# Product-key routing: the second selection reads 80 staircase sums, and two leading expert pairs move behind it

### What is the reference?

```python
def peer_ffn(x, w_q, sub_keys, u, v):
    q = (x @ w_q).reshape(b, s, PEER_HEADS, 2, PEER_DQ // 2)
    sc = jnp.einsum('bshcd,hcnd->bshcn', q, sub_keys)
    s1, i1 = lax.top_k(sc[..., 0, :], 16)
    s2, i2 = lax.top_k(sc[..., 1, :], 16)
    cand = (s1[..., :, None] + s2[..., None, :]).reshape(b, s, 8, 256)
    cidx = (i1[..., :, None] * 128 + i2[..., None, :]).reshape(b, s, 8, 256)
    top_s, pos = lax.top_k(cand, 16)
    eidx = jnp.take_along_axis(cidx, pos, axis=-1)
    gate = jax.nn.softmax(top_s, axis=-1)
    hid = gelu(x . u[eidx]);  out = sum(gate * hid * v[eidx])
```

### Which lines change?

The second selection no longer reads all 256 sums of a head but 80, written in five strips of 16: rank 0 with 16 partners, rank 1 with 16, ranks 2 and 3 with 8 each, 4 to 7 with 4 each, 8 to 15 with 2 each. The position found in the strips is decoded to the two ranks by shifts. In the order of the pairs, 11 of the 17 leading pairs now stand before TensorE's wait for the routing, not 13; one stands behind the transposes as before, and five, not three, between the first blocks of `spread`. ScalarE and GpSimd follow this order; GpSimd splits pairs 0 to 13 before its first block product (0 to 14 before the change), and three pairs, not two, between the blocks.

```diff
--- before.py
+++ after.py
@@ -69,6 +69,8 @@
 SLOTS = S_PLEG + N_PLEG
 
 
+STAIR = 5
+CANDS = STAIR * TOPK
 PAIRS = NKEYS // 2
 QUARTERS = 4
 QI = NKEYS // QUARTERS
@@ -76,6 +78,7 @@
 TB = 16
 NB = SEQ // TB
 LEAD = QP + 1
+EARLY = QP - 8
 assert NB == QP
 
 
@@ -138,6 +141,7 @@
 A_W = A_GL + 2 * 512
 ARENA = A_W + 512
 A_RT = A_B
+assert A_RT + 4768 <= ARENA
 assert A_PT + 3 * 384 <= ARENA and A_P + 4 * 384 <= A_TMP
 
 
@@ -267,7 +271,7 @@
         xn = ar(A_XN, T, D)
         pqT = ar(A_PQ, HC, SEQ)
         sc = ar(A_SC, T, HC, NKEYS)
-        cand = ar(A_CAND, T, PH, TOPK * TOPK)
+        cand = ar(A_CAND, T, PH, CANDS)
         Bh = ar(A_B, TB * P).bitcast(BF16).rearrange("p (a b c) -> p a b c", a=2, b=TB)
         Eh = ar(A_E, TB * QI).bitcast(BF16).rearrange("p (a b c) -> p a b c", a=2, b=TB)
         Ah = ar(A_A, 3 * TB * QI).bitcast(BF16).rearrange("p (a k b c) -> p a k b c", a=2, k=3, b=TB)
@@ -282,7 +286,8 @@
         i16b = ar(A_RT + 1024, T * HC * TOPK // 2).bitcast(BF16)
         c16 = ar(A_RT + 1536, T, PH, TOPK)
         p16 = ar(A_RT + 1792, T, PH, TOPK).bitcast(U32)
-        ab16 = ar(A_RT + 2048, 2, T, PH * TOPK).bitcast(U32)
+        ab16 = ar(A_RT + 2048, 2, T * PH * TOPK).bitcast(U32)
+        step16 = ar(A_RT + 4000, 3, T * PH * TOPK).bitcast(U32)
         ranks2 = ar(A_RT + 2560, 2 * T * PH * TOPK).bitcast(BF16).rearrange("p (c n b) -> p c n b", c=2, b=2)
         rout = ar(A_RT + 3072, 3, T, PH * TOPK)
         gden = ar(A_RT + 3840, 2, T, PH)
@@ -684,10 +689,11 @@
                 scores(3)
                 for k in range(1, 4):
                     hidden(0, k, 4)
-                with pe.Fori(1, QP // 4 - 1) as i:
+                with pe.Fori(1, EARLY // 4) as i:
                     for k in range(4):
                         hidden(i, k, 4)
-                hidden(0, QP - 4)
+                for p in range(EARLY, EARLY + 3):
+                    hidden(0, p)
 
                 for b in range(4):
                     pe.matmul(bank(b, 512), zeros, finite, start=True, stop=False, skip_group_check=True)
@@ -698,12 +704,12 @@
                     for t in range(T):
                         ins = pe.transpose(bank(6 + k // 2, P, at=(k % 2) * SEQ + t * P), rout[:, k, t, :], ident)
                 ins.then_inc(rout_ps, 1)
-                hidden(0, QP - 3)
+                hidden(0, EARLY + 3)
                 pe.wait_ge(rout_dve, L + 1)
                 for n in range(NB):
                     spread(q0 + n, n % 2, n)
-                    if n in (1, 3, 5):
-                        hidden(0, QP - 2 + n // 2)
+                    if n % 2 and n < 2 * (LEAD - EARLY - 4):
+                        hidden(0, EARLY + 4 + n // 2)
 
                 with pe.Fori(0, QP // 4) as i:
                     for k in range(4):
@@ -904,17 +910,18 @@
                 high(L, u_slot(2))
                 scores_out(3)
                 lead(0, range(1, 4))
-                with act.Fori(1, QP // 4 - 1) as i:
+                with act.Fori(1, EARLY // 4) as i:
                     lead(i, range(4))
+                lead(EARLY // 4, range(2))
                 act.wait_ge(ge_in, L + 1)
                 act.activation(c16, c16, ACT.Exp).then_inc(ge_ok, 1)
-                lead(QP // 4 - 1, range(2))
+                lead(EARLY // 4, range(2, 4))
                 act.wait_ge(rout_dve, L + 1)
                 for n in range(NB):
                     gates_out(0, 0, n)
-                    if n in (1, 3):
-                        lead(QP // 4 - 1, (2 + n // 2,))
-                    elif n == 5:
+                    if n % 2 and n < 2 * (QP - EARLY - 4):
+                        lead(EARLY // 4 + 1 + n // 8, (n // 2 % 4,))
+                    elif n == 2 * (QP - EARLY - 4) + 1:
                         gelu(0, QP)
 
 
@@ -1007,18 +1014,18 @@
                 for n in REST:
                     if S_OUT + 1 < n < S_EXP:
                         low(L, n)
-                with pool.Fori(0, QP // 4 - 1) as i:
+                with pool.Fori(0, EARLY // 4) as i:
                     for k in range(4):
                         low(L, u_slot(k), i)
-                for p in range(QP - 4, QP - 1):
+                for p in range(EARLY, EARLY + 6):
                     low(L, u_slot(p))
                 for n in range(NB):
 
                     pool.wait_ge(e_ok, L * QUARTERS * NB + n + 1)
                     pool.tensor_tensor(Ah[:, n % 2, 2, :, :], Eh[:, n % 2, :, :],
                                        last(g3[:, 2, n * TB:(n + 1) * TB, 0], QI), ALU.mult).then_inc(a3_ok, 1)
-                    if n in (1, 3):
-                        low(L, u_slot(QP - 1 + n // 2))
+                    if n % 2 and EARLY + 6 + n // 2 < LEAD:
+                        low(L, u_slot(EARLY + 6 + n // 2))
                 with pool.Fori(0, QP // 4) as i:
                     for k in range(4):
                         low_half(pool, L, v_slot(k), i, 1, vlo2_ok)
@@ -1344,10 +1351,14 @@
                     m = range(4 * g, 4 * g + 4)
                     best16([v16[:, t, j, :] for j in m], [i16[:, t, j, :] for j in m], [sc[:, t, j, :] for j in m])
 
-                for t in range(T):
-                    c4 = cand[:, t, :, :].rearrange("p h (a b) -> p h a b", a=TOPK)
-                    vv = v16[:, t, :, :].rearrange("p (h c) k -> p h c k", c=2)
-                    step(dve.tensor_tensor(c4, last(vv[:, :, 0, :], TOPK), mid(vv[:, :, 1, :], 2, TOPK), ALU.add))
+                first, second = (v16.rearrange("p t (h c) k -> p (t h) c k", c=2)[:, :, c, :] for c in range(2))
+                flat = cand.rearrange("p t h n -> p (t h) n")
+                n_ = T * PH
+                for k in range(STAIR):
+                    rows_, width = max(1, 1 << k >> 1), TOPK >> max(0, k - 1)
+                    a = first[:, :, 0:1] if k == 0 else first[:, :, rows_:2 * rows_]
+                    out_ = flat[:, :, k * TOPK:(k + 1) * TOPK].rearrange("p n (a b) -> p n a b", b=width)
+                    step(dve.tensor_tensor(out_, last(a, width), mid(second[:, :, 0:width], 2, rows_), ALU.add))
                 settle()
                 for t in range(T):
                     m = range(PH)
@@ -1355,12 +1366,24 @@
 
                 step(dve.tensor_copy(gden[:, 0, :, :], c16[:, :, :, 0]))
 
-                step(dve.tensor_scalar(ab16[:, 0, :, :], p16.rearrange("p t h k -> p t (h k)"), 4, None, ALU.logical_shift_right))
-                step(dve.tensor_scalar(ab16[:, 1, :, :], p16.rearrange("p t h k -> p t (h k)"), 15, None, ALU.bitwise_and))
+                pos_ = p16.rearrange("p t h k -> p (t h k)")
+                shift, scaled, used_ = (step16[:, k, :] for k in range(3))
+                step(dve.tensor_scalar(shift, pos_, 4, 7, ALU.logical_shift_right, ALU.bitwise_xor))
+                step(dve.tensor_scalar(scaled, pos_, 15, 16, ALU.bitwise_and, ALU.bitwise_or))
                 step(dve.tensor_copy(i16b, i16.rearrange("p t m k -> p (t m k)")))
                 settle()
                 dve.tensor_tensor(c16, c16, last(gden[:, 0, :, :], TOPK), ALU.subtract).then_inc(ge_in, 1)
-                step(dve.tensor_copy(ranks2, last(ab16.rearrange("p c t n -> p c (t n)"), 2)))
+                step(dve.tensor_scalar(scaled, scaled, 2, None, ALU.logical_shift_left))
+                settle()
+                step(dve.tensor_tensor(ab16[:, 0, :], scaled, shift, ALU.logical_shift_right))
+                settle()
+                step(dve.tensor_tensor(used_, ab16[:, 0, :], shift, ALU.logical_shift_left))
+                settle()
+                step(dve.tensor_tensor(used_, scaled, used_, ALU.bitwise_xor))
+                settle()
+                step(dve.tensor_scalar(ab16[:, 1, :], used_, 2, 15, ALU.logical_shift_right, ALU.bitwise_and))
+                settle()
+                step(dve.tensor_copy(ranks2, last(ab16, 2)))
                 settle()
 
                 N16 = T * PH * TOPK
```

### What did one profiled run look like?

One profiled execution on the slowest core, in us unless ns is written; L12 is line 12 of the kernel. 1 busy time (PEld: TensorE's weight loads), 2 busy tenths in 40 slices (PEclk: granted clock), 3 DMA queues, 4 the chain that ended last, 5 costly groups with the idle time before them and its releaser, 6 DMA issues.

```text
span 2454.5 us, 50704 instructions
## 1 busy us (share of the span) xinstructions
PE 2245.5 (91%) x20062; PEld 2022.9 (82%) x20080; DVE 1825.3 (74%) x2671; ACT 930.3 (38%) x1305; POOL 1140.3 (46%) x482
## 2 busy tenths in 40 slices
PE   4899997688999999999888999966889999999997
PEld 4778896677999999999877779965779999999997
DVE  2534489999988888777436445999999888886773
ACT  3343443233344334343434434432334433443433
POOL 3722588533433444444456135874334334444444
PEclk9999998799999999999988999986999999999999
DMA  4401343133444444455333023521334444444552
GB/s 176 155 35 71 134 165 114 53 137 121 170 170 160 166 171 171 171 186 188 142 117 121 36 86 125 179 92 55 136 137 171 159 167 172 171 164 178 184 187 91
DMA packets 47708, 342.66 MB, mean 140 GB/s; under 512 B 5488, under 2 KB 5488, under 8 KB 6384
## 3 DMA queue, kind: packets, MB, share of 16 engines
q1 hardware_dynamic: 46896, 336.89, 38.2%
q10 hardware_dynamic: 704, 4.26, 0.5%
HBM read 340.08 MB, written 1.05 MB: 139 GB/s over the span
## 4 chain that ended last, share of the span: by engine, by line
PE 72%; DVE 23%; ACT 2%; issue 2%; DMA 0%; DVEq 0%; SPq 0%; ACTq 0%
PE psum L412 20%; PE psum L413 19%; PE psum L414 19%; DVE arena L1424 6%; PE psum L651 4%; PE psum L426 2%; DVE arena L1334 1%; DVE arena L1420 1%; DVE wl L345 1%; DVE arena L1436 1%; DVE arena L1331 1%; PE psum L578 1%; PE psum L534 1%; DVE arena L1419 1%; PE psum L561 1%
## 5 line engine op out<-in xcount | busy, mean ns | idle before, releaser
L345 POOL TENSOR_TENSOR wl<-ring,wh 128x1024 fp32r<-128x1024 f32 (+1 forms) x404 | 1030.2, 2571 | 1127.6 <-ACT wh L338 1127.6
L338 ACT ACTIVATE wh<-ring 128x1024 fp32r<-128x1024 f32 x628 | 625.5, 1046 | 458.8 <-PE psum L414 458.8
L412 PE MATMUL psum<-xh,wh 128*128 128x256 f32 (+1 forms) x2320 | 667.9, 288 | 8.5 <-POOL wl L345 7.9
L413 PE MATMUL psum<-xl,wh 128*128 128x256 f32 (+1 forms) x2320 | 658.8, 284 | 0.0
L414 PE MATMUL psum<-xh,wl 128*128 128x256 f32 (+1 forms) x2320 | 658.8, 284 | 0.0
L412 PEld LDWEIGHTS psum<-xh,wh 128*128 128x128 f32 (+1 forms) x2320 | 446.2, 192 | 15.1 <-POOL wl L345 6.4
L412 PE MATMUL psum<-wh,Wh 128*128 128x512 f32 (+1 forms) x1056 | 415.3, 393 | 38.8 <-DVE Wl L1448 36.7
L413 PEld LDWEIGHTS psum<-xl,wh 128*128 128x128 f32 (+1 forms) x2320 | 446.5, 192 | 1.3
L414 PEld LDWEIGHTS psum<-xh,wl 128*128 128x128 f32 (+1 forms) x2320 | 445.9, 192 | 0.2
L413 PE MATMUL psum<-wl,Wh 128*128 128x512 f32 (+1 forms) x1056 | 411.2, 389 | 0.0
L414 PE MATMUL psum<-wh,Wl 128*128 128x512 f32 (+1 forms) x1056 | 409.8, 388 | 0.0
(11 more groups left out here) (221 smaller groups left out, 2587.9 us busy)
## 6 DMA issues: line engine op xcount, KB each, us to landing
ring<-stream SPq DMA_DIRECT2D x318, 1024.0 KB, 4.8
arena<-keys ACTq DMA_DIRECT2D x2, 1024.0 KB, 5.9
smr<-rows SPq DMA_DIRECT2D x1, 1090.0 KB, 11.0
smr<-rows ACTq DMA_DIRECT2D x1, 1090.0 KB, 5.1
h<-x SPq DMA_DIRECT2D x1, 1024.0 KB, 5.0
out<-h ACTq DMA_DIRECT2D x1, 1024.0 KB, 4.0
sm<-cols SPq DMA_DIRECT2D x1, 728.0 KB, 9.1
kst<-consts SPq DMA_DIRECT2D x1, 495.0 KB, 7.7
```

The lines of the kernel that those rows point to most:

```text
L338: nc.scalar.activation(wh[:, buffer_of(L, n), c], ring[:, (L * SLOTS + n) % RING, c], ACT.Copy).then_inc(hi_ok, 1)
L345: eng.tensor_tensor(wl[:, b, c], ring[:, (L * SLOTS + n) % RING, c], wh[:, b, c].bitcast(F32), ALU.subtract).then_inc(done, 1)
L412: pe.matmul(o, a[0], b[0], start=start, stop=False, **kw)
L413: pe.matmul(o, a[0], b[1], start=False, stop=False, **kw)
```

### What were the times without the change?

| what | value |
|---|---|
| time, median of 3 | 2456.19 us |
| profiled execution, span | 2454.5 us |
| TensorE matmul busy | 2245.5 us (91%) |
| VectorE busy | 1825.3 us (74%) |
| GpSimd busy | 1140.3 us (46%) |
| low part by GpSimd (L345), 404 times | mean 2571 ns |
| cast of the high part (L338), 628 times | mean 1046 ns |

### Faster or slower?

Slower: a run takes 1.8% more time than it did.

The changed kernel takes 2499.72 us, median of 4 runs (2497.29 to 2501.87), beside 2456.28 us for the kernel before, 4 runs. The ratio is 1.0179, 95% interval 1.0159 to 1.0198: slower by 43.4 us, outside the range and on the other side. The profiled execution has a span of 2499.8 us (2454.5 us before).

A forecast was written before the change was run, and what follows sets the result against it. TensorE sets the pace but waits for VectorE: routing 14.5 us earlier per layer, less 6 us of longer blocks, leaves 8.5; GpSimd's late split cuts this to 6.5, 13 us in all. Predicted 2443 us, 8 in 10 between 2431 and 2453.

The forecast's parts named there:

- the split of pair 13 needs pair 11: GpSimd before its first block product: this split waits behind the transposes, so the first block gains only 5 to 7 us.
- the blocks behind the first to run closer together: Blocks of spread after the first: closer blocks give back part of the first block's loss; 6.5 us per layer expected.
- The strongest way to the other side: GpSimd's late first product and two close TensorE idle stretches cost over 15 us per layer: 2464 us; slower 0.05.
- The routing's gain: VectorE's routing, after selection, sums and decode, comes about 14.5 us earlier in each layer.
- The selection itself: Second selection on VectorE: 80 instructions per layer, over 80 values instead of 256, save some 14 us.
- The sums: VectorE's sums, 6.70 us, become five small operations of about 0.4 us, saving 4.6 us.
- The decode: VectorE's decode adds five small operations, 2.3 us, or up to 7 us if they stall like the mask.
- A moved pair: Between blocks of spread: two blocks and a pair take about 9 us, two bare blocks 6; stage grows about 6 us.
- the 20.9 us of waits per layer: TensorE waits this long for VectorE in blocks of spread without a pair between them; moved pairs fill bare blocks.
- The wait for the routing: TensorE reaches this wait earlier by roughly what the routing gains, and still waits about 10 us per layer.

### Why was the prediction wrong?

The forecast was 2443 us, 13 us faster; measured were 2499.7 us, 43.4 us slower (1.0159 to 1.0198).

**The main cause: GpSimd splits each leading pair one place too early, and that closes a ring of waits.** A split is GpSimd's subtraction of the low part of a pair's weights; a gate product is its multiplication of the third gate part, one for each block of `spread`, which TensorE needs for that block. The change has GpSimd split pairs 0 to 13 before its first gate product and pairs 14, 15, 16 behind the products of blocks 1, 3 and 5. There are two split buffers, so a pair's split needs the pair two before it used; in the new order pair 11 is used behind the transposes, and pairs 12, 13, 14 behind blocks 1, 3, 5. So each of these four splits waits for work that TensorE does at that very place, and the product of the next block waits behind it in GpSimd's queue. TensorE then stood four times 7.6 us per layer, 61.0 us in all. With nothing changed but GpSimd's splits moved two gate products later, the kernel took 2463.1 us, 36.6 us less: the waits for GpSimd fell from 61.0 to 2.4 us, and those for VectorE's part of the blocks grew from 17.7 to 33.9. With nothing changed in the old kernel but its splits moved two products earlier, it took 2474.0 us, 18.2 us more, with four such waits; this order alone, with the old selection, took 2510.6 us with all eight.

**The step that failed: the ring was seen once and counted once.** The prediction did say that the split of pair 13 needs pair 11 and holds back the first block, by 7.5 to 9.5 us, and that size was right: the first block started 16.7 us behind the transposes, not 8.7. It did not follow the same dependence to the splits of pairs 14, 15 and 16, which are the same case, and took the blocks behind the first to run closer together. They did not: three more waits of 7.65 us, 23 us per layer, stood where the forecast had none, and from the first block to the first weighted operand of layer 0 the changed kernel took 84.8 us, beside 62.7 before and 74.0 with the later splits. The strongest way to the other side was put at over 15 us per layer from this cause, 2464 us, and called improbable; the real loss was 20.0 and 21.0 us in the two layers.

**The routing's gain was mis-sized: 10.1 us per layer, not 14.5.** The selection itself was right: 16.1 us instead of 30.7, 14.7 us less, where 14 were estimated. The sums saved 2.7 us, not 4.6. The decode cost 9.4 us more, where 2.3 to 7 were allowed: 15.4 us beside 6.0. The comparisons behind it gave 2.1 us back. Five instructions came out at 2.5 to 2.8 us instead of 0.3 to 0.7 beside GpSimd's splits (one of them, the mask, had done so before), and so did one of the five sums; the section on the hardware below has the rows.

**A moved pair was mis-sized: it lengthens the blocks by 4.1 to 5.6 us, not 3.** The forecast took two blocks and a pair as 9 us, and two bare blocks as 6. With the later splits, five pairs between the blocks made that stretch 74.0 and 72.7 us in the two layers, and three 62.7 and 64.5 before: 11.3 and 8.1 us for two pairs. The own work of a pair, 48 matmuls, is 5.6 us, so a pair put between the blocks hid at most 1.5 us of it. Of the 20.9 us of waits per layer that the forecast put into blocks with no pair between them, 5.8 in layer 0 stood before blocks 0, 1 and 5, which have pairs beside them, so there was less to fill. In that stretch VectorE and GpSimd hold each other up: two of VectorE's block products took 3.75 or 5.18 us beside a split, 1.6 us otherwise. That this is why so little is hidden is argued, not shown.

**The wait for the routing was mis-sized: 14.65 us, not about 10.** The forecast had TensorE come to that wait earlier by about what the routing gains. It came 14.5 us earlier in the changed kernel (48.4 us behind the sums in layer 0, not 62.9): two pairs of 5.6 us, and 2.4 us of waits for splits that went with them (1.5 us in that stretch, not 3.9). The routing came only 10.1 us earlier.

**So the move of two pairs is a loss even without the ring.** It takes two pairs from a stretch where they hid VectorE's work. With the strips alone TensorE waited 0.9 us per layer for the routing; with the two pairs moved it waited 14.65 us per layer. Strips alone: 2443.2 us. Strips and moved pairs with the later splits: 2463.1 us. Of these 19.9 us, 12.3 stand between the sums and the first weighted operand in the two profiles. That the strips alone reach the very time that was forecast is chance: the forecast's sum had other terms.

**What stays open.** With the later splits the profile has this part of both layers as long as before (145.8 and 144.9 us, beside 144.6 and 146.4), yet the kernel's median is 7.4 us above that of before (ratio 1.0023, interval 1.0011 to 1.0035). Of the 6.6 us between the profiled spans, 2.4 us come between the first weighted operand of layer 0 and the sums of layer 1, and 4.5 us behind the first weighted operand of layer 1. The granted clock was 0.83 to 0.92 from 510 to 550 us in that run and 1.00 before, which points to TensorE's clock, but no run isolates it. The 5.1 us by which layer 0 of the changed kernel came late to its sums were lost ahead of every changed line, with a low clock of TensorE from 200 to 220 us (0.50, beside 0.74 before).

### What carries over to other kernels?

In an engine's queue, an operation that waits for the consumer of a buffer must stand behind everything that the same consumer needs first; with n buffers, write down for each refill (here a split) which use frees its buffer and where on the consumer's side that use now stands, and do it again for every refill when the consumer's order moves, not only for the first. When a producer gets shorter, move work behind the wait for it only if that work is hidden there, and measure the two edits apart. Here the shorter selection alone gave 12.6 us, and the reordering that came with it cost 56.6.

### What did the runs show of the hardware?

**Small VectorE instructions wait for a whole GpSimd instruction.** In the decode, single instructions over 128x256 elements took 0.28 to 0.43 us or 2.50 to 2.53 us. GpSimd's timeline of the same stretch of the changed kernel:

```profile
365.36 5.01 POOL L350 TENSOR_TENSOR wl<-ring,wh 128x1024 fp32r<-128x1024 f32 x2 [0.95 <-ACT wh L343]
371.12 4.81 POOL L350 TENSOR_TENSOR wl<-ring,wh 128x1024 fp32r<-128x1024 f32 x2 [0.75 <-ACT wh L343]
```

Two halves of a split run from 365.36 to 370.37, 2.5 us each, and the next two from 371.12. VectorE's instructions of 2.51 us started at 365.60 and 368.14 and ended within 0.3 us of the halves' ends; the one at 370.68, in the gap between the two splits, took 0.43 us; the next, at 371.14, took 2.53. The Trainium skill, "SBUF — State Buffer", section "SBUF: two separate sides", says that VectorE and GpSimd share one pair of ports as an exclusive lock held for a full instruction by whichever starts first, and that of VectorE's instructions those in a two-port mode or with two SBUF inputs take it (the latter only against a GpSimd instruction that reads SBUF). The trace agrees: the stalled ones are shifts and casts from SBUF and operations on two SBUF operands, 2.5 to 2.8 us each (the mode of the ones with one input is not in the trace), while no MAX8 of the changed kernel took over 0.3 us, beside the same splits. A chain of dependent small instructions beside a busy GpSimd costs up to one GpSimd instruction per link, here 9.4 us more for five added links.

**The clock of TensorE shifts whole stretches by about 5 us from run to run.** Ahead of every changed line, windows of the kernel before and of the changed kernel show different granted clocks (columns: PE, PEld, DVE, ACT and POOL busy, clock, DMA share, GB/s):

```profile
200.00:210.00 10.00, 10.00 (x64) 8.41 (x63) 5.52 (x26) 5.89 (x22) 2.31 (x2) 0.86 0.00 0
210.00:220.00 10.00, 9.78 (x40) 6.45 (x41) 7.93 (x22) 2.09 (x3) 0.00 (x0) 0.62 0.01 2
```

```profile
200.00:210.00 10.00, 10.00 (x38) 7.69 (x37) 3.44 (x17) 2.70 (x10) 2.31 (x2) 0.50 0.00 0
210.00:220.00 10.00, 10.00 (x44) 8.83 (x44) 4.94 (x15) 2.64 (x10) 0.00 (x0) 0.50 0.00 1
```

The first two rows are of the kernel before, the last two of the changed one. From 180 to 200 us TensorE had been busy for all 20 us in both, at 1.00 and 0.96. In the 20 us behind that, in code that is the same in both, it got 0.86 and 0.62 of the full clock in one run and 0.50, the lower of its two levels (1.2 GHz), in the other. The sums of layer 0 began at 336.01 and 341.08 us; in the runs with the later splits, the earlier splits, the strips alone and the new order alone at 335.98, 331.92, 331.28 and 335.78 us. The clock from 200 to 220 us goes with it in all six profiles: 1.00 in the two that came at 331.3 and 331.9 us, 0.74 in the three at 335.8 to 336.0, 0.50 in the one at 341.1. Twenty us at 0.74 or 0.50 of the full clock are, by estimate, 5 or 10 us of lost work, which is about what they came late. Why the clock fell in some runs and not in others no run shows. A difference of 5 us in a single profile of this kernel says nothing of an edit.
